# Holding the value weights back for the turned rows, and four reorderings around the output projection

**Trace summary.** How to read it: one execution, slowest core, us unless ns; L and a number is a source line. 1 busy time by engine, 2 the same in 40 slices (tenths; PEclk the granted TensorE clock), 3 DMA queues, 4 the chain that set the end, 5 groups by cost and what they waited for, 6 DMA issues and landing times.

```text
span 1236.0 us, 25041 instructions; the slowest of 8 cores (1226.5 to 1236.0 us)
## 1 busy us (share of the span) xinstructions
PE 1197.2 (97%) x8880; PEld 656.7 (53%) x8880; DVE 844.0 (68%) x1474; ACT 733.7 (59%) x1404; POOL 636.5 (51%) x757
## 2 busy tenths in 40 slices
PE   5999999999898999999999999999999999999997
PEld 2666666566343445444466666566644444554443
DVE  4588887777594278636577777877769515875487
ACT  3788888788323367531368888888842435763300
POOL 5377667567412555662036667657650254567500
PEclk9999999999998999999999999999999999999999
DMA  8486678877848930499347777798675694008512
GB/s 213 83 161 134 144 162 173 155 137 162 187 129 103 163 67 2 71 148 185 108 112 153 135 163 127 154 182 181 152 164 143 116 162 76 1 1 135 105 68 77
DMA packets 103783, 157.38 MB, mean 127 GB/s; under 512 B 66544, under 2 KB 68592, under 8 KB 103664
## 3 DMA queue, kind: packets, MB, share of 16 engines
q0 software_dynamic: 22896, 78.80, 40.1%
q1 hardware_dynamic: 80768, 76.98, 23.5%
HBM read 192.73 MB, written 27.00 MB: 178 GB/s over the span
## 4 chain that ended last, share of the span: by engine, by line
PE 85%; DMA 5%; DVE 4%; ACT 2%; issue 2%; POOL 2%; SPq 0%; POOLq 0%; DVEq 0%; ACTq 0%
PE PS L305 85%; DMA ARENA<-ARENA 1%; DMA XT<-ARENA 1%; DMA ARENA<-xp 1%; DMA WBIG<-woa 1%; POOL ARENA L1473 1%; DVE ARENA L1147 1%; DVE ARENA L1157 1%; DVE ARENA L1144 1%; ACT L685 1%; ACT ARENA L761 0%; DVE ARENA L1032 0%; POOL ARENA L1414 0%; DVE ARENA L1160 0%; DVE ARENA L1115 0%
## 5 line engine op out<-in xcount | busy, mean ns | idle before, releaser
L305 PE MATMUL PS<-XT,WH 128*128 128x512 bf16 x2560 | 590.4, 381 | 6.1 <-ACT ARENA L815 3.4
L305 PEld LDWEIGHTS PS<-XT,WH 128*128 128x128 bf16 x2560 | 243.4, 98 | 277.0 <-issue 13.9
L305 PE MATMUL PS<-WBIG,OT 128*128 128x512 bf16 x1024 | 228.3, 381 | 4.9 <-DMA WBIG<-woa 2.7
L305 PEld LDWEIGHTS PS<-WBIG,OT 128*128 128x128 bf16 x1024 | 99.1, 98 | 123.7 <-issue 9.3
L685 ACT ACT_TABLE_LOAD x108 | 138.6, 1283 | 3.0 <-PEq L141 1.1
L1167 DVE SCALAR_TENSOR_TENSOR ARENA<-ARENA,PS 128x512 f32<-128x512 f32 (+1 forms) x80 | 46.6, 591 | 136.0 <-ACT ARENA L816 136.0
L305 PE MATMUL PS<-WH,XT 128*128 128x128 bf16 x2048 | 129.5, 219 | 0.0
L1429 POOL TENSOR_TENSOR ARENA<-ARENA 128x4 f32<-128x4 f32 x64 | 43.3, 676 | 154.3 <-DVE ARENA L1032 154.3
L305 PEld LDWEIGHTS PS<-WH,XT 128*128 128x128 bf16 x2048 | 119.6, 98 | 4.1
L1473 POOL TENSOR_TENSOR ARENA<-ARENA,GB 128x512 bf16<-128x512 f32 (+1 forms) x68 | 86.7, 1302 | 65.9 <-DVE ARENA L1194 65.9
L305 PE MATMUL PS<-WBIG,XT 128*128 128x512 bf16 x512 | 112.8, 379 | 0.0
(11 more groups left out here) (162 smaller groups left out, 1879.5 us busy)
## 6 DMA issues: line engine op xcount, KB each, us to landing
WH<-wia POOLq DMA_DIRECT2D x64, 512.0 KB, 8.7
ARENA<-s SPq DMA_DIRECT2D x32, 512.0 KB, 5.3
sso<-ARENA SPq DMA_DIRECT2D x32, 512.0 KB, 7.6
WH<-wuz POOLq DMA_DIRECT2D x32, 512.0 KB, 9.0
ARENA<-xp SPq DMA_DIRECT2D x24, 512.0 KB, 6.2
WBIG<-woa POOLq DMA_DIRECT2D x32, 256.0 KB, 5.6
WBIG<-wv POOLq DMA_DIRECT2D x16, 512.0 KB, 11.6
WBIG<-wob POOLq DMA_DIRECT2D x16, 512.0 KB, 8.0
```

Source lines behind the costliest of these rows:

```text
L305: return pe.matmul(out, lhsT=lhsT, rhs=rhs, start=start, stop=stop, skip_group_check=True)
```

**Starting point.**

| what | value |
|---|---|
| median of 3 runs | 1241.32 us (1239.72 to 1242.11) |
| profiled execution: its time, its span | 1237.02 us, 1236.0 us (core 3) |
| spans of cores 0 to 7 | 1235.7, 1228.2, 1227.3, 1236.0, 1229.5, 1233.0, 1228.8, 1226.5 us |
| TensorE busy on core 3 | 1197.2 us, 97% |
| VectorE, ScalarE, GpSimd busy | 844.0, 733.7, 636.5 us |
| TensorE's gaps for WBIG<-woa, cores 0, 1, 3, 5 | 0.9, 1.5, 2.7, 3.9 us |
| TensorE's gaps for XT<-ARENA, cores 0 and 1 | 1.1, 1.8 us |
| granted clock in 300 to 325 us, cores 3, 5, 7 | 0.93, 0.86, 0.93 |

**Task.**

```python
# layer 0: HGRN2, 16 heads of 128, chunks of 64
q, f_logit, i_in, gate = split(x @ w_in)
o, s_new = hgrn2_recurrence(silu(q), log_f, i_in, s0)
o = o * rsqrt(mean(o**2, -1) + EPS) * gnorm
x = layer_norm(ALPHA * x + (o * silu(gate)) @ w_out, g0, b0)
# layer 1: gated MLP over chunks of 128 positions
u, v = split(gelu(x @ w_in[:, :4096])); z = x @ w_in[:, 4096:]
v = (v - mean(v)) * rsqrt(var(v) + EPS) * lnv_g + lnv_b
mixed = einsum('gts,bnsgc->bntgc', tril(w_s), v) + b_s
x = layer_norm(ALPHA * x + (u * mixed * silu(z)) @ w_out, g1, b1)
```

**Patch.** Seven edits. The value weights (wv) wait for the last turned tile. The 16 halves of the output weights (woa) are spread over 13 steps instead of 15. The rows of the layer norm's gain and bias are loaded in other steps. In the last head both squares come ahead of the first logarithm. The value norm's work is split in another way: VectorE subtracts the mean and multiplies by the gain, GpSimd multiplies by 1/sigma; the sample tile stays as it was. The banks of the "b" items are shifted by one in the second pass. At the start, casts of the input move ahead of other work.

```diff
-                k = ... if ab == "a" else 5 + (2 * n + nh) % 3
+                k = ... if ab == "a" else 5 + (2 * n + nh + p) % 3
...
                 sq(U)
+                sq(U + 1)
                 rln(U)
                 rex(U)
-                sq(U + 1)
                 rln(U + 1)
...
+            x_cast(6)
             tz(0)
-            x_cast(6)
+            x_cast(7)
             tq(0)
...
-                v.wait_ge(S["ars"], x + 1)
+                if VTILES[p][n] == 8:
+                    v.wait_ge(S["ars"], x + 1)
...
+                    else:
+                        v.scalar_tensor_tensor(out=vg, in0=vg, scalar=st[0:rows, 24:25], in1=GB[0:rows, nb * 512:(nb + 1) * 512],
+                                               op0=ALU.subtract, op1=ALU.mult)._wait_ge(S["vag"], x + 1).then_inc(S["vnorm"], 1)
...
+                    if ti < 8:
+                        g.tensor_scalar(out=NG[n % 2][nb], in0=VG[n % 2][nb], scalar1=STT[ln_index(p, "v", n) % 4][:, 26:27], scalar2=None,
+                                        op0=ALU.mult)._wait_ge(S["vnorm"], 4 * tt + nb + 1).then_inc(S["gng"], 1)
...
-                load_part(woa, (k - 1) // 2, 64 * ((k - 1) % 2))
-                if k == H - 1:
-                    load_part(woa, 7, 64)
+                for i in range(16 * (k - 1) // 13, min(16, 16 * k // 13)):
+                    load_part(woa, i // 2, 64 * (i % 2))
...
-                g.wait_ge(S["poa"], 2 * (TB[p] + NT[p]) - 1)
+                g.wait_ge(S["poa"], 2 * (TB[p] + NT[p]))
+                g.wait_ge(S["d_xt", 7], 16 * (2 * p + 1))
                 load_big(wv, 0)
                 load_big(wv, 1)
...
-                        if gr == 1:
-                            g.wait_ge(S["poa"], 2 * (TB[p] + NT[p]))
...
-                    if k == (15 if p == 0 else 12):
+                    if k == (15 if p == 0 else 13):
...
                         load_gain(0)
-                    if k == (11 if p == 0 else 10):
+                    if k == (10 if p == 0 else 11):
...
                         load_bias(0)
```

More of the change, by code:

```diff
@@ L450, in out_item @@
                 tt = TB[p] + n
-                k = (2 * n + nh + 1 - p) % 5 if ab == "a" else 5 + (2 * n + nh) % 3
+                k = (2 * n + nh + 1 - p) % 5 if ab == "a" else 5 + (2 * n + nh + p) % 3
                 if e0 == 0:
@@ L934, in program_act @@
             x_first(5)
-            x_cast(7)
             x_first(6)
             x_first(7)
-            x_cast(8)
             tz(1)
@@ L941, in program_act @@
             tq(1)
+            x_cast(8)
             tg(0)
@@ L1190, in v_norm @@
                 st = STT[x % 4]
-                v.wait_ge(S["ars"], x + 1)
+                if VTILES[p][n] == 8:
+                    v.wait_ge(S["ars"], x + 1)
                 for nb in range(4):
                     vg = VG[n % 2][nb][0:rows, :]
-                    v.tensor_scalar(out=vg, in0=vg, scalar1=st[0:rows, 24:25], scalar2=st[0:rows, 26:27], op0=ALU.subtract,
-                                    op1=ALU.mult)._wait_ge(S["vag"], x + 1).then_inc(S["vnorm"], 1)
+                    if VTILES[p][n] == 8:
+                        v.tensor_scalar(out=vg, in0=vg, scalar1=st[0:rows, 24:25], scalar2=st[0:rows, 26:27], op0=ALU.subtract,
+                                        op1=ALU.mult)._wait_ge(S["vag"], x + 1).then_inc(S["vnorm"], 1)
+                    else:
+                        v.scalar_tensor_tensor(out=vg, in0=vg, scalar=st[0:rows, 24:25], in1=GB[0:rows, nb * 512:(nb + 1) * 512],
+                                               op0=ALU.subtract, op1=ALU.mult)._wait_ge(S["vag"], x + 1).then_inc(S["vnorm"], 1)
             def mix_out(p, n):
@@ L1312, in program_dve @@
             v.memset(VM[64:128, :], 0.0)
+            v.tensor_tensor(out=lbc[:, 32:48], in0=lbc[:, 0:16], in1=lbc[:, 16:32], op=ALU.subtract)._wait_ge(S["d_par"], 48).then_inc(S["vc"], 1)
             x_cast(8)
-            v.tensor_tensor(out=lbc[:, 32:48], in0=lbc[:, 0:16], in1=lbc[:, 16:32], op=ALU.subtract)._wait_ge(S["d_par"], 48).then_inc(S["vc"], 1)
             v.wait_ge(S["ac0"], 1)
@@ L1345, in program_dve @@
                 v.wait_ge(S["guz"], UZN[p, 0, "end"])
+                if p == 0:
+                    v.wait_ge(S["d_gb"], 16)
                 for n in range(NT[p]):
@@ L1471, in scaled @@
                     g.wait_ge(S["pmix"], MIX[tt - 2, 3])
+                if ti < 8:
+                    g.wait_ge(S["ars"], ln_index(p, "v", n) + 1)
                 for nb in range(4):
-                    g.tensor_tensor(out=NG[n % 2][nb][0:rows, :], in0=VG[n % 2][nb][0:rows, :], in1=GB[0:rows, nb * 512:(nb + 1) * 512],
-                                    op=ALU.mult)._wait_ge(S["vnorm"], 4 * tt + nb + 1).then_inc(S["gng"], 1)
+                    if ti < 8:
+                        g.tensor_scalar(out=NG[n % 2][nb], in0=VG[n % 2][nb], scalar1=STT[ln_index(p, "v", n) % 4][:, 26:27], scalar2=None,
+                                        op0=ALU.mult)._wait_ge(S["vnorm"], 4 * tt + nb + 1).then_inc(S["gng"], 1)
+                    else:
+                        g.tensor_tensor(out=NG[n % 2][nb][0:rows, :], in0=VG[n % 2][nb][0:rows, :], in1=GB[0:rows, nb * 512:(nb + 1) * 512],
+                                        op=ALU.mult)._wait_ge(S["vnorm"], 4 * tt + nb + 1).then_inc(S["gng"], 1)
             def cache_rows(nb):
@@ L1665, in program_pool @@
                             load_big(wv, 7)
-                if p == 0:
-                    g.wait_ge(S["d_gb"], 16)
                 for n in range(NT[p]):
```

**Estimate beforehand.** TensorE, busy 97% of the span, bounds the kernel, so only gaps can be won. Slowest core 0 wins 2.3 + 1.6 + 0.9 + 1.1, about 6 us, and ends 5 to 6 us earlier: 1235.5 us, range 1230 to 1240.5.

**Effect.** Run time went up by 0.83%.

The kernel after takes 1251.3 us in the median, against 1240.52 us for the kernel before in the same comparison: ratio 1.0083, 95% interval 1.0061 to 1.0105. It is slower by about 10 us. Medians here are taken over all runs, while ratios leave out those in which one die was slow at a lower clock, as in one of its four runs, 1301.65 us; the median of the other three is 1248.62 us. The profiled execution took 1253.97 us; its cores span 1236.2 to 1252.9 us, on average 1243.6 us where the kernel before has 1230.6 us.

A forecast was written before the change was run, and what follows sets the result against it.

The forecast's parts named there:

- the value norm's split: Scale moved off VectorE, leaving GpSimd four operations per tile; its gaps were 0.5 us in all, so nothing counted.
- The four gaps: TensorE's waits on core 3 for last output weights, squares, a bank and first gate: 2.7, 2.3, 1.6 and 3.4 us.
- waits for the output weights: TensorE's wait for the last output weights: 2.7 us on core 3, 0.9 us on core 0, removed by ending two steps earlier.
- the squares: Two TensorE waits for a square, 2.3 us together, expected to be removed.
- the bank: TensorE's wait before the last projection for a bank VectorE frees late, 1.6 us, expected to be removed.
- the first gate: TensorE's 3.4 us wait on core 3 for ScalarE's first gate, removed by holding value weights back; none on core 0.
- a core like core 0: Slowest core, 1235.7 us, which sets the time: no gap at the gate, wins about 6 us.
- lost clock: On core 3, the gap at the first gate left 0.88 of the clock granted over 28 us, costing 3.4 us more.
- some tenths of gain: At the start, casts moving ahead of evacuations would win some tenths of a us.
- The backlog behind the value weights: Two 512 KB pieces go out some 14 us later near full DMA; 6 us of backlog may delay gate or value weights.
- the way to slower: Backlog makes TensorE wait for weights, 5 us in each pass with clock, giving about 1245 us; slower given 0.06.
- The likely case: Gate weights or the last value weights come late through the DMA backlog, costing 1 to 2 us.

**Why the prediction was wrong.**

**The main cause.** The prediction took the value norm's split as free: "its gaps were 0.5 us in all, so I count nothing". It moved the multiplication by 1/sigma to GpSimd as an operation of a tensor with a column. That operation takes 1.55 us for 128x512 at its least and 2.58 us for the first of four, which runs beside VectorE; the four took 7.20 us for a tile where the product with the gain took 5.10 us. TensorE waited ten times, 8.5 us in all, and the value rows of the two passes grew from 68.0 to 72.9 us and from 76.8 to 81.5 us. The split alone on the kernel before gave 1250.03 us against 1238.98 us, and with the split alone taken back the whole change took 1240.99 us instead of 1251.3. With all edits kept, the same split and GpSimd's operation written as a product of two tensors, the second being the column spread over 512, the four took 5.37 us and the kernel 1235.98 us against 1236.64 us. So the whole of the loss over the value rows is the form of one instruction. Two things hid it. A gap of 0.5 us was read as slack without limit, while the timeline had 1.4 us of it in the tile looked at. And the four operations were counted, not timed: the trace of before had both forms at 128x128, the operation with a column at 652 ns in the mean of 32 (L1421) and the product with a column spread out at 414 ns (L1414).

**The four gaps.** The prediction said that the waits for the output weights, the squares, the bank and the first gate would go. They did, on all cores: the output projections took 2.9 and 1.2 us less, the last gate groups 1.8 us, the first 0.3 us. The sum, about 6 us on average, is what the prediction gave a core like core 0. For core 3, where it saw 3.4 us of gap at the first gate and 3.4 us of lost clock, the same 28 us after the change hold 132 matmuls instead of 102. So the waits and their sizes were right; what two of the four cures cost was not, as follows. With only the squares and the banks left of the change the kernel took 1233.1 us against 1236.64 us, ratio 0.9959 or 5 us (2 to 8 us by its interval), where the prediction has 2.3 + 1.6 us for them.

**The start.** The prediction counted some tenths of gain, "where casts move ahead of evacuations". It was a loss: the start took 37.0 to 38.1 us in the kernels with the new order and 33.9 to 35.5 us in those with the old. On the core shown ScalarE's cast of the eighth tile waits 3.19 us for its input, and what TensorE needs stands behind it. With the norm put back the kernel took 1240.99 us, with the norm and the casts 1238.86 us, so of some 3 us at the start about 2 us reached the time, at the edge of what the intervals part. The order of ScalarE's work was judged by its durations, not by when its input lands.

**The output weights two steps earlier.** The prediction counted their 2.7 us of gap and no price. The price was in the heads: with the loads in the new steps the heads of pass 1 took 280.5 us, with the old ones 275.4 us. TensorE waited longer for turned keys, 27.5 us against 9.8 us summed over the cores, 21.8 us of it in one wait a core, in pass 1, where two halves of the output weights now go out just ahead of 512 KB of gain rows. Putting the output weights and the norm rows back in their old steps, on top of the norm and the casts, saved 3.5 us, 1238.86 to 1235.33 us, more than the gap gave; the two were not put back one by one. The page before showed DMA at 0.6 to 0.8 in most slices of that stage.

**The backlog behind the value weights.** The prediction gave it 1 to 2 us, and up to 5 us a pass as the way to slower. The likely case came about: in the kernel after TensorE waited up to 2.1 us for gate weights and 0.6 us for value weights, 0.9 us on average for both, and not at all in the kernel before. The way to slower did not. The gain from holding the weights back was as small: letting them go early again, with norm, casts and loads put back, changed nothing measurable, ratio 0.9959 against 0.9964.

**What to carry to other kernels.**

Before work is moved to an engine off the critical path, time the very form of instruction it will have there, at its size and beside its neighbours, and read the slack of each repeat in the timeline: 1.4 us of slack and 2.3 us of lateness gave a wait of 0.9 us, in every second tile. A gap won by an earlier load can be paid for where that load now runs, so the stage it moves into has to be read too. In an engine that keeps its order, nothing that waits for a DMA may stand ahead of what TensorE needs next.

**What the runs showed of the hardware.**

GpSimd's multiplication of 128x512 f32 to bf16 by one column of scalars takes 1.55 us at its least and up to 2.58 us beside VectorE; the product of two tensors, the second spread from one column, takes 1.03 us at its least and 1.48 us beside VectorE. The Trainium skill, page "GPSIMD Engine Reference", section 4.1 "Engine selection", has one-input elementwise work on GpSimd at roughly line rate and two-input work about twice slower than VectorE's; here VectorE's forms with one and with two tensor inputs took 0.53 and 0.74 us at their least for 128x512, so the form with one was the further behind on GpSimd, 2.9 times against 1.4, and the measurement decides.

Which engine is slowed depends on the pair of forms. VectorE's operation on two tensors takes 0.743 us at its least, and 1.137 us in the median beside GpSimd's product; beside GpSimd's column form its median stays at 0.746 us, and it is GpSimd that stretches. The Trainium skill, page "SBUF — State Buffer", section "Who interferes with whom", says that a VectorE instruction with two SBUF inputs contends with a GpSimd instruction that reads SBUF; these traces agree, as in either pair at least one of the two takes longer than alone.

At the start of the kernel after, cores 0 and 3, which waited 1.9 and 1.2 us for the moves, kept a granted clock of 1.00 from 28 to 40 us; the other six, with 2.2 to 3.3 us, had 0.72 to 0.86, a part of the stretch at the lower of the two levels (1.2 GHz, not 2.4). That wait is not all there is to it: in the five kernels with the old order of casts it was 0.7 to 0.9 us, and 10 of their 40 cores still had 0.72 to 0.90.
